# First rows and first weights in depth halves, and a first activation table ahead of them, in an eight-core two-layer encoder kernel

## The chip, the cores and the metric

One Trainium2 chip, eight of its cores. All cores run the same program on their own share of the sequence. The metric is the device time of the slowest core, in microseconds, as the median of several executions. Nothing is exchanged between cores, so each core's time is its own.

## The reference, cut to what matters

The reference is a two-layer encoder of width 1024 over 16 meta tokens and 1024 tokens. The first layer is a gated linear recurrence:

```python
q, f, i, g = jnp.split(x @ w_in, 4, axis=-1)
q = jax.nn.silu(q) * (A_DK ** -0.5)
fg = lb + (1.0 - lb) * jax.nn.sigmoid(f)      # forget gate, lower bound lb
k, v = 1.0 - fg, i
...
o = rms_norm(o, g_gain) * jax.nn.silu(g)      # g: the output gates
return o @ w_out
```

Then come a SwiGLU feed-forward block, a shared key and value projection, a second layer with sliding-window attention over those keys and values, and a second feed-forward block. Every block ends in a layer norm of alpha times the rows plus the block's output. Only the first products of the first layer are touched here: `x @ w_in` for the output gates `g` of heads 0 to 3.

## The kernel before, in words

**Tiles.** Each core owns 128 rows (tile 0) and works on a side tile of 80 rows (64 rows before its own and the 16 meta tokens, tile 1). In the first layer it also runs over seven history tiles of 128 rows (tiles 2 to 8), of which it needs the forget gates and values. The mixer runs in two groups of four heads (`NG = 2`), in each group the parts g, q, f, i in this order. A weight unit is 128 partitions by 1024 floats (512 KB): two depth tiles of 128 rows by 512 columns, so that four units make the full depth of 1024. The rows x0 are 512 KB, x1 320 KB.

**Exact products.** Every float32 operand is split in two float32r numbers. ScalarE copies the raw tile to the high part (L547, `split_hi`), VectorE subtracts it from the raw tile to give the low part (L556, `split_lo`; some later units on GpSimd), and each product is three matmuls: high by high (L585), high by low (L586), low by high (L587). For the q part and the own f part the weights stand still and both row tiles stream together (L720, L721).

**Queues and order.** `PIECES` lists the products in the order in which TensorE makes them, and `UNITS` the tiles to load in the order of their first use. SyncE (SP, `stream`, L495 to L521) issues the loads in that order into five raw buffers; a load waits until the low part of the buffer's earlier unit is made. `split_points` (L295) says at which places of ScalarE's and VectorE's programs which units are split; `FREE_AT` is the count of finished pieces after which a unit's high and low buffers may be written. In the first group the order of units is x0, g0 to g3 (short for the units of `("g", 0, k)`), x1, q0 to q3, x8 (history tile), f0 to f3, and six more history tiles. Point "start" splits x0, g0 to g3, x1, q0 and q1; point ("g", 0, 0) splits none; point ("g", 0, 1) splits q2, q3, x8, f0 and f1.

**The start of each engine.** GpSimd clears SQ (L1238). TensorE waits for that and runs nine float32 matmuls over it (`keep_clock`, L740; 18 records in the trace), then `mix_block` for g of tile 0, for g of tile 1, `heads_tensor` for q (L720), `bias_tensor` (L728 to L735), and the f tiles. ScalarE runs "start", then issues six small table loads (L873 to L878), then the SiLU of each g tile (L882), each followed by its split point; after the second it computes an exponential for the gates' lower bound (L886). VectorE runs the low parts of the same points and, behind those of ("g", 0, 1), `lower_bound` (L1125 to L1136): a subtraction (L1128), the wait for ScalarE's exponential, a reciprocal (L1130) and three small steps. `bias_tensor` reads what they leave:

```python
            pe.wait_ge(c_load, N_LOAD)
            nc.tensor.matmul(bank[5][0:BH, 0:VEC_W], tab[:, :], hot[:, :], ...)   # L731
            pe.wait_ge(c_lb, 6)                                                   # after L1136
            for j in range(2):
                m = nc.tensor.transpose(bank[4][:, ...], lrow[:, j, :], ...)      # L734
```

TensorE stands in `bias_tensor` between the q part and the first f tile (`mix_block`, first L585 on XRH).

Of the kernel before, what the change touches and what calls it, by code (L numbers as in the profile page):

```python
# [18 lines left out]
F32 = mybir.dt.float32  # L19
F32R = mybir.dt.float32r  # L20
ACT = mybir.ActivationFunctionType
ALU = mybir.AluOpType
# [5 lines left out]
KT = D // P  # L28
# [4 lines left out]
ROWS = [OWN, CHUNK + META]  # L33
# [17 lines left out]
TINY = 2.0 ** -64  # L51
# [14 lines left out]
RAW = 5  # L66
# [77 lines left out]
def product_blocks():  # L144
# [6 lines left out]
    for g in range(NG):  # L151
        for part in "gqfi":
            tiles = {"g": [0, 1], "q": ["w"], "f": F_TILES, "i": I_TILES}[part]
            for t in tiles:
                x = None if t == "w" else ("x", t) if t < 2 else ("x", t, g, part)
                panel((part, g, t), [(part, g, k) for k in range(4)], x)
# [46 lines left out]
for _n, (_name, _w, _x) in enumerate(PIECES):  # L203
    for _u in (_x, _w):
        if _u is not None:
            if _u not in LAST_USE:
                UNITS.append(_u)

            LAST_USE[_u] = DONE[_name] if _name[0] == "out" else _n + 1
UNIT_NO = {u: n for n, u in enumerate(UNITS)}  # L210
WEIGHTS = [u for u in UNITS if u[0] != "x"]
# [39 lines left out]
def raw_places():  # L251
    places, turn = [], []
    ends = [start for start, _ in RAW_STAGES[1:]] + [len(UNITS)]
    for (start, more), end in zip(RAW_STAGES, ends):

        oldest = (turn.index(places[-1]) + 1) % len(turn) if places else 0
        turn = [len(turn) + i for i in range(more)] + turn[oldest:] + turn[:oldest]
        places += [turn[i % len(turn)] for i in range(end - start)]
    return places


RAW_PLACE = raw_places()
RAW_TURN = [RAW_PLACE[:n + 1].count(RAW_PLACE[n]) for n in range(len(UNITS))]

# [30 lines left out]
def split_points():  # L295

    points = [("start", 0, None)]

# [62 lines left out]
def trunk(nc, A, out):  # L361
    ctx = ExitStack()
    with ctx:
        def sem(name):
            return ctx.enter_context(nc.semaphore(name))
# [109 lines left out]
        raw_loaded = [sem(f"raw_loaded{i}") for i in range(RAW_FROM[-1])]  # L475
        hi_done, gemm = sem("hi_done"), sem("gemm")

        lo_done, lo_done_pool = sem("lo_done"), sem("lo_done_pool")

        def wait_split(engine, n):  # L480

            engine.wait_ge(lo_done_pool if LO_POOL[n] else lo_done, LO_COUNT[n])

        def places(u):
# [8 lines left out]
            return XRH[n].rearrange("p k n -> p (k n)"), XRL[n].rearrange("p k n -> p (k n)"), KT * P  # L493

        def stream(sp):  # L495
            for n, u in enumerate(UNITS):
                place = RAW_PLACE[n]
                before = raw_before(n)
# [70 lines left out]
        def product(pe, name, xh, xl, rows, to, first=True, last=True, between=None):  # L569

            units = dict(BLOCKS)[name]
            for i, (w, x) in enumerate(units):
# [37 lines left out]

        MIX = [name for name, _ in BLOCKS if name[0] in "gfi" and len(name[0]) == 1 and name[2] != "w"]
        MIX_NO = {name: n for n, name in enumerate(MIX)}
# [127 lines left out]
        def mixer_tensor(pe):  # L742
# [126 lines left out]

        def mixer_scalar(act):  # L870
            split_hi(act, "start")

# [315 lines left out]

        def mixer_vector(dve):
            split_lo(dve, "start")  # L1190
            for g in range(NG):
# [1120 lines left out]
```

## Time and profile before

| | us |
|---|---|
| Median of 3 runs (lowest, highest) | 690.17 (687.81, 691.35) |
| The profiled execution's own time | 694.69 |
| Its span, slowest core (fastest core) | 691.9 (681.0) |
| TensorE busy in that span | 662.6 (96%) |
| VectorE, ScalarE, GpSimd busy | 465.5, 356.7, 123.0 |

How to read it: the span is from the first to the last instruction of the slowest core, and the time has 2.8 us around it. The median of the runs is 4.5 us below this one execution. TensorE is the busiest engine by far, so what counts is where TensorE stands idle, and what ends each of those stretches.

### The profile page before, as it was taken

The numbers are of one execution on the slowest core, as the hardware profiler recorded it, in microseconds if no ns is written. First come the engines' busy times: TensorE is split into PE (matmuls) and PEld (weight loads), VectorE is DVE, ScalarE is ACT, GpSimd is POOL, SyncE is SP. The second block draws the span as 40 slices with busy tenths as digits, with TensorE's granted clock in tenths as the row PEclk, the third lists the DMA queues.
The fourth block names the chain that finished last, engine by engine and source line by source line (L and its number), as shares of the span: only waits on it lengthen the run. The fifth ranks groups of instructions, "written<-read, shape, count | busy, mean of one in ns | idle before, by whom it ended". The sixth has DMA issues, their size and how long they took to land.

```text
span 691.9 us, 10939 instructions; the slowest of 8 cores (681.0 to 691.9 us)
## 1 busy us (share of the span) xinstructions
PE 662.6 (96%) x3450; PEld 550.1 (80%) x3450; DVE 465.5 (67%) x635; ACT 356.7 (52%) x519; POOL 123.0 (18%) x93
## 2 busy tenths in 40 slices
PE   7999989999999999999999999999999988899995
PEld 6779868887988778887677988899978766688884
DVE  3552477782843567767983777777675777877784
ACT  4651375554551556546433456554344664676661
POOL 0052530000452500003104000000018530300000
PEclk9999999999999999999999999999999999888887
DMA  8971379934641421268656897787724887999930
GB/s 235 271 212 61 122 112 155 209 112 122 176 130 40 136 99 63 91 150 256 194 172 222 235 310 225 227 233 218 223 75 124 302 275 247 314 338 324 329 119 31
DMA packets 35734, 129.53 MB, mean 187 GB/s; under 512 B 4080, under 2 KB 4288, under 8 KB 35680
## 3 DMA queue, kind: packets, MB, share of 16 engines
q1 hardware_dynamic: 32256, 116.73, 53.5%
q0 software_dynamic: 3008, 11.62, 9.1%
q10 hardware_dynamic: 416, 0.50, 0.3%
q8 instruction: 29, 0.48, 0.3%
q14 instruction: 25, 0.20, 0.1%
HBM read 124.50 MB, written 4.33 MB: 186 GB/s over the span
## 4 chain that ended last, share of the span: by engine, by line
PE 77%; DVE 8%; ACT 4%; issue 4%; DMA 3%; POOL 2%; DVEq 0%; ACTq 0%; SPq 0%; POOLq 0%
PE bank L585 13%; PE bank L587 12%; PE bank L586 12%; PE bank L1456 9%; PE bank L1559 5%; PE bank L1560 5%; PE bank L1561 5%; PE bank L1457 4%; DMA raw<-in_weights 3%; PE bank L720 3%; DVE WL L556 2%; PE bank L664 2%; PE bank L816 2%; ACT WH L547 2%; PE bank L721 1%
## 5 line engine op out<-in xcount | busy, mean ns | idle before, releaser
L556 DVE TENSOR_TENSOR WL<-raw,WH 128x1024 fp32r<-128x1024 f32 x144 | 178.8, 1289 | 62.4 <-ACT WH L547 62.1
L547 ACT ACTIVATE WH<-raw 128x1024 fp32r<-128x1024 f32 x156 | 155.1, 1049 | 13.5 <-DMA raw<-in_weights 12.8
L585 PE MATMUL bank<-WH,XB 128*128 128x512 f32 (+1 forms) x200 | 84.0, 420 | 6.8 <-DVE WL L556 4.6
L585 PE MATMUL bank<-WH,XRH 128*128 128x512 f32 x224 | 90.2, 403 | 0.3 <-issue 0.2
L587 PE MATMUL bank<-WH,XRL 128*128 128x512 f32 x224 | 88.8, 396 | 0.0
L586 PE MATMUL bank<-WL,XRH 128*128 128x512 f32 x224 | 88.8, 396 | 0.0
L1456 PE MATMUL bank<-XB,WH 128*128 128x416 f32 x288 | 87.3, 368 | 0.0
L586 PE MATMUL bank<-WL,XB 128*128 128x512 f32 (+1 forms) x200 | 81.6, 408 | 0.0
L587 PE MATMUL bank<-WH,XB 128*128 128x512 f32 (+1 forms) x200 | 81.5, 407 | 0.0
L556 DVE TENSOR_TENSOR XRL<-raw,XRH 128x1024 fp32r<-128x1024 f32 x28 | 36.7, 1315 | 57.5 <-ACT XRH L547 57.5
L1457 PE MATMUL bank<-XB,WL 128*128 128x208 f32 x288 | 74.3, 258 | 0.0
L1559 PE MATMUL bank<-WH,HWH 128*128 128x512 f32 (+1 forms) x132 | 55.0, 416 | 2.7 <-DVE HWL L1689 2.7
L1457 PEld LDWEIGHTS bank<-XB,WL 128*128 128x128 f32 x288 | 55.0, 191 | 0.4
L1456 PEld LDWEIGHTS bank<-XB,WH 128*128 128x128 f32 x288 | 54.1, 188 | 1.2
L1560 PE MATMUL bank<-WL,HWH 128*128 128x512 f32 (+1 forms) x132 | 54.2, 411 | 0.0
L1561 PE MATMUL bank<-WH,HWL 128*128 128x512 f32 (+1 forms) x132 | 54.2, 410 | 0.0
L585 PEld LDWEIGHTS bank<-WH,XB 128*128 128x128 f32 (+1 forms) x200 | 37.9, 190 | 19.2 <-issue 9.8
L1397 POOL TENSOR_TENSOR stat<-stat,minus_half 128x1 f32<-128x1 f32 (+1 forms) x6 | 6.4, 1065 | 249.6 <-DVE stat L1373 249.6
L587 PEld LDWEIGHTS bank<-WH,XRL 128*128 128x128 f32 x224 | 42.2, 188 | 10.2
L585 PEld LDWEIGHTS bank<-WH,XRH 128*128 128x128 f32 x224 | 42.2, 188 | 10.1 <-issue 0.8
L586 PEld LDWEIGHTS bank<-WL,XRH 128*128 128x128 f32 x224 | 42.3, 189 | 9.4
L587 PEld LDWEIGHTS bank<-WH,XB 128*128 128x128 f32 (+1 forms) x200 | 37.9, 189 | 11.0
(229 smaller groups left out, 1192.4 us busy)
## 6 DMA issues: line engine op xcount, KB each, us to landing
raw<-in_weights SPq DMA_DIRECT2D x156, 512.0 KB, 6.9
raw<-in_hist SPq DMA_DIRECT2D x28, 512.0 KB, 5.5
bias_raw<-in_weights SPq DMA_DIRECT2D x15, 512.0 KB, 10.1
out_raw<-in_weights SPq DMA_DIRECT2D x8, 512.0 KB, 9.6
bias_scratch<-AO POOLq DMA_DIRECT2D x1, 3712.0 KB, 41.2
R<-in_weights SPq DMA_DIRECT2D x7, 512.0 KB, 9.8
side_raw<-in_weights SPq DMA_DIRECT2D x6, 512.0 KB, 9.3
gainB<-in_ln_gain POOLq DMA_DIRECT2D x4, 512.0 KB, 6.0
```

Of the source, the lines that this page charges most:

```text
L547: nc.scalar.activation(hi, raw_of(u), ACT.Copy).then_inc(hi_done, 1)
L556: nc.vector.tensor_tensor(lo, raw_of(u), hi.bitcast(F32), ALU.subtract)\
L585: nc.tensor.matmul(to, sh, wh, start=one, stop=False)
L586: nc.tensor.matmul(to, sh, wl, start=False, stop=False)
L587: m = nc.tensor.matmul(to, sl, wh, start=False, stop=end)
L664: m = nc.tensor.matmul(bank[2][:, cols], FH[:, c, cols], VH[k % 2][:, cols], start=k == 0 and a == 0, stop=k == HIST - 1 and a == GROUP - ...
L720: nc.tensor.matmul(to[:, 0:2 * BOTH], WH[at][:, cols], XB[:, k, :], start=k == 0, stop=False)
L1456: nc.tensor.matmul(bank[m][:, 0:2 * BOTH], WH[at][:, cols], XB[:, k, :], start=k == 0, stop=False)
L1457: return nc.tensor.matmul(bank[m][:, 0:BOTH], WL[at][:, cols], XB[:, k, 0:BOTH], start=False, stop=k == KT - 1)
L1559: nc.tensor.matmul(to, sh, wh, start=j == 0 and k == 0, stop=False)
L1560: nc.tensor.matmul(to, sh, wl, start=False, stop=False)
L1561: m = nc.tensor.matmul(to, sl, wh, start=False, stop=j == FG - 1 and k == 1)
```

## The change

ScalarE waits for GpSimd's first memset and runs a one-element SiLU; `tiny` is therefore set before SQ. The rows x0, x1 and the weight unit g0 are loaded, and split into high and low, in two depth halves each, in the order x0 first half, x1 first half, g0 first half, g0 second half, x0 second half, x1 second half. The g products of the first group are made unit by unit, for tile 0 and tile 1 in turn. This moves x1 in the order of units from the sixth to the third place. Computed from the planner's lists: all units from the seventh on keep their order, buffers and split points, apart from q2, q3, x8 and f0, which move from point ("g", 0, 1) to point ("g", 0, 0); f1 stays at ("g", 0, 1).

```diff
@@ product_blocks
+            if (part, g) == ("g", 0):
+                for k in range(4):
+                    for t in tiles:
+                        panel((part, g, t), [(part, g, k)], ("x", t))
+                continue
@@ raw buffers and split points
+BEGIN = 3
 RAW_PLACE = raw_places()
-RAW_TURN = [RAW_PLACE[:n + 1].count(RAW_PLACE[n]) for n in range(len(UNITS))]
+RAW_TURN = [RAW_PLACE[:n + 1].count(RAW_PLACE[n]) + (RAW <= RAW_PLACE[n] < RAW + 6) - (RAW_PLACE[n] < BEGIN)
+            for n in range(len(UNITS))]
-    points = [("start", 0, None)]
+    points = [("begin", 0, BEGIN), ("start", 0, None)]
@@ trunk
+        BEGIN_PARTS = [(0, 0), (2, 0), (1, 0), (1, 1), (0, 1), (2, 1)]
...
+        def begin_stream(sp):
+            for i, (n, h) in enumerate(BEGIN_PARTS):
+                u = UNITS[n]
+                part, cols = begin_part(n, h)
+                src = A[f"x{u[1]}"] if u[0] == "x" else A["weights"][WEIGHT_NO[u]]
+                sp.dma_start(part, src[:, cols * h:cols * (h + 1)]).then_inc(raw_loaded[RAW + i], 16)
+
+        def begin_high(act):
+            for i, (n, h) in enumerate(BEGIN_PARTS):
+                act.wait_ge(raw_loaded[RAW + i], 16)
+                m = nc.scalar.activation(begin_places(n, h)[0], begin_raw(n, h), ACT.Copy)
+                if i < len(BEGIN_PARTS) - 1:
+                    m.then_inc(begin_hi, 1)
+                else:
+                    m.then_inc(hi_done, BEGIN)
+
+        def begin_low(dve):
+            for i, (n, h) in enumerate(BEGIN_PARTS):
+                last = i == len(BEGIN_PARTS) - 1
...
+                m = nc.vector.tensor_tensor(lo, begin_raw(n, h), hi.bitcast(F32), ALU.subtract)
+                if last:
+                    m.then_inc(lo_done, BEGIN)
+                else:
+                    m.then_inc(begin_lo, 1)
+
+        def begin_tensor(pe):
...
+            for k in range(2):
+                pe.wait_ge(begin_lo, 3 + k)
+                for t in range(2):
+                    m = pass_of(1, t, k, bank[t][0:ROWS[t], :], ROWS[t], k == 0)
+                    if k == 1:
+                        m.then_inc(gemm, 1)
+            for w in range(1, 4):
+                wait_split(pe, UNIT_NO[("g", 0, w)])
+                for t in range(2):
+                    for k in (2 * w, 2 * w + 1):
+                        m = pass_of(UNIT_NO[("g", 0, w)], t, k, bank[t][0:ROWS[t], :], ROWS[t], False)
+                    m.then_inc(gemm, 1)
+
         def stream(sp):
+            begin_stream(sp)
             for n, u in enumerate(UNITS):
+                if n < BEGIN:
+                    continue
@@ mixer_tensor
             for g in range(NG):
-                mix_block(pe, "g", g, 0)
-                if g > 0:
+                if g == 0:
+                    begin_tensor(pe)
+                else:
+                    mix_block(pe, "g", g, 0)
                     state_tensor(pe, g - 1, 0)
-                mix_block(pe, "g", g, 1)
+                    mix_block(pe, "g", g, 1)
@@ mixer_scalar, mixer_vector, mixer_gpsimd
         def mixer_scalar(act):
+            act.wait_ge(pads, 1)
+            nc.scalar.activation(set_row[0:1, 3:4], tiny[0:1, 0:1], ACT.Silu)
+            begin_high(act)
             split_hi(act, "start")
         def mixer_vector(dve):
+            begin_low(dve)
             split_lo(dve, "start")
         def mixer_gpsimd(pool):
+            nc.gpsimd.memset(tiny[:, :], TINY)
             nc.gpsimd.memset(SQ[:, :], 0.0).then_inc(pads, 1)
-            nc.gpsimd.memset(tiny[:, :], TINY)
```

`pass_of` makes the three matmuls of one depth tile, high by high, high by low, low by high.

## Rows read from the trace of the kernel before

**Rows 1.** The cores: span, and mean granted clock of TensorE.

```profile
core 0: 691.9 us, clock 0.969
core 1: 690.7 us, clock 0.968
...
core 7: 690.8 us, clock 0.972
```

**Rows 2.** Busy time of core 0 in stretches; then granted clock, DMA share, GB/s.

```profile
2.50:11.00 8.50, 6.20 (x17) 4.67 (x17) 2.36 (x2) 3.50 (x4) 0.00 (x0) 1.00 0.98 263
11.00:14.40 3.40, 3.39 (x8) 2.73 (x9) 2.34 (x2) 2.94 (x4) 0.00 (x0) 0.51 1.02 312
14.40:23.75 9.35, 9.35 (x42) 6.58 (x42) 4.52 (x5) 3.36 (x5) 0.00 (x0) 1.00 0.96 282
23.75:33.41 9.66, 9.66 (x65) 9.44 (x63) 6.05 (x6) 7.08 (x9) 0.00 (x0) 1.00 0.93 258
36.19:100.00 63.81, 62.50 (x297) 50.76 (x298) 29.65 (x35) 28.65 (x39) 29.30 (x23) 1.00 0.48 122
```

**Rows 3.** Timeline of core 0, TensorE from its start to the first f tile.

```profile
1.73 6.98 PE L740 MATMUL bank<-SQ 128*128 128x256 f32 x18 [1.73 <-POOL SQ L1238]
...
11.01 0.77 PE L585 MATMUL bank<-WH,XB 128*128 128x512 f32 x1 [2.31 <-DVE WL L556]
...
33.41 0.95 PE L731 MATMUL bank<-FH 32*16 32x464 f32 x2
35.76 0.26 PE L734 MATMUL bank<-const,FH 8*128 8x8 f32 x2 [1.40 <-DVE FH L1136]
36.19 0.47 PE L585 MATMUL bank<-WH,XRH 128*128 128x512 f32 x1 [0.18 <-issue]
```

**Rows 4.** Timeline of core 0, from f1's landing to the lower bound.

```profile
27.75 1.06 ACT L547 ACTIVATE WH<-raw 128x1024 fp32r<-128x1024 f32 x1 [0.31 <-DMA raw<-in_weights]
29.22 1.06 ACT L547 ACTIVATE WH<-raw 128x1024 fp32r<-128x1024 f32 x1 [0.41 <-DMA raw<-in_weights]
31.88 1.28 ACT L886 ACT_TABLE_LOAD   x1 [1.59 <-DVE FH L1128]
...
31.52 0.27 DVE L1128 TENSOR_TENSOR FH<-FH 8x128 f32<-8x128 f32 x1
```

**Rows 5.** DMA issues, the load of x0 alone: KB, us from issue (at 1.06) to landing.

```profile
raw<-in_x SPq DMA_DIRECT2D x1, 512.0 KB, 4.9
```

**Rows 6.** The chain of waits, core 0, the load of f1: start, us, what.

```profile
20.93 8.15 DMA raw<-in_weights
```

**Rows 7.** Timeline of core 0, ScalarE and VectorE in the first 22 us.

```profile
6.04 1.28 ACT L547 ACT_TABLE_LOAD   x1 [6.04 <-DMA raw<-in_x]
...
10.78 1.06 ACT L547 ACTIVATE WH<-raw 128x1024 fp32r<-128x1024 f32 x1 [1.44 <-DMA raw<-in_weights]
...
18.47 1.06 ACT L547 ACTIVATE WH<-raw 128x1024 fp32r<-128x1024 f32 x1 [0.59 <-DMA raw<-in_weights]
...
21.54 0.60 ACT L882 ACTIVATE GS<-bank 128x512 f32<-128x512 f32 x1 [2.00 <-PE bank L587]
...
9.65 1.22 DVE L556 TENSOR_TENSOR WL<-raw,WH 128x1024 fp32r<-128x1024 f32 x1
...
19.64 1.23 DVE L556 TENSOR_TENSOR WL<-raw,WH 128x1024 fp32r<-128x1024 f32 x1 [0.42 <-ACT WH L547]
```

**Rows 8.** Other cores, timeline: cores 1, 2, 7 at L734.

```profile
35.10 0.26 PE L734 MATMUL bank<-const,FH 8*128 8x8 f32 x2 [1.22 <-DVE FH L1136]
...
35.45 0.26 PE L734 MATMUL bank<-const,FH 8*128 8x8 f32 x2 [2.39 <-DVE FH L1136]
...
36.28 0.35 PE L734 MATMUL bank<-const,FH 8*128 8x8 f32 x2 [3.22 <-DVE FH L1136]
```

**Rows 9.** Core 1 behind L734, columns as in rows 2.

```profile
36.00:38.00 2.00, 2.00 (x6) 1.61 (x5) 2.00 (x3) 0.46 (x1) 0.81 (x2) 0.50 0.81 232
```

More of the change, by code:

```diff
@@ L209 @@
             LAST_USE[_u] = DONE[_name] if _name[0] == "out" else _n + 1
+UNITS_OF = {}
+for _name, _w, _x in PIECES:
+    UNITS_OF.setdefault(_name, []).append((_w, _x))
 UNIT_NO = {u: n for n, u in enumerate(UNITS)}
@@ L476, in trunk @@
         hi_done, gemm = sem("hi_done"), sem("gemm")
+        begin_hi, begin_lo = sem("begin_hi"), sem("begin_lo")
         lo_done, lo_done_pool = sem("lo_done"), sem("lo_done_pool")
@@ L493, in places, with begin_part, begin_places @@
             return XRH[n].rearrange("p k n -> p (k n)"), XRL[n].rearrange("p k n -> p (k n)"), KT * P
+        BEGIN_PARTS = [(0, 0), (2, 0), (1, 0), (1, 1), (0, 1), (2, 1)]
+        def begin_part(n, h):
+            u = UNITS[n]
+            cols = places(u)[2] // 2
+            return raw[RAW_PLACE[n]][:, cols * h:cols * (h + 1)], cols
+        def begin_places(n, h):
+            u = UNITS[n]
+            hi, lo, cols = places(u)
+            if u[0] == "x":
+                return hi[:, 4 * h:4 * h + 4, :], lo[:, 4 * h:4 * h + 4, :]
+            return hi[:, 512 * h:512 * (h + 1)], lo[:, 512 * h:512 * (h + 1)]
@@ new lines, in begin_raw @@
+        def begin_raw(n, h):
+            part, _ = begin_part(n, h)
+            return part.rearrange("p (k n) -> p k n", k=4) if UNITS[n][0] == "x" else part
+        def begin_stream(sp):
+            for i, (n, h) in enumerate(BEGIN_PARTS):
+                u = UNITS[n]
+                part, cols = begin_part(n, h)
+                src = A[f"x{u[1]}"] if u[0] == "x" else A["weights"][WEIGHT_NO[u]]
+                sp.dma_start(part, src[:, cols * h:cols * (h + 1)]).then_inc(raw_loaded[RAW + i], 16)
@@ new lines, in begin_high @@
+        def begin_high(act):
[10 more added lines that the diff above has]
+                if last:
+                    dve.wait_ge(hi_done, BEGIN)
+                else:
+                    dve.wait_ge(begin_hi, i + 1)
+                hi, lo = begin_places(n, h)
+                m = nc.vector.tensor_tensor(lo, begin_raw(n, h), hi.bitcast(F32), ALU.subtract)
+                if last:
+                    m.then_inc(lo_done, BEGIN)
+                else:
+                    m.then_inc(begin_lo, 1)
@@ new lines, in begin_tensor, with pass_of @@
+        def begin_tensor(pe):
+            def pass_of(n, t, k, to, rows, first):
+                w = PLACE[UNITS[n]]
+                wh, wl = WH[w][:, 512 * (k % 2):512 * (k % 2 + 1)], WL[w][:, 512 * (k % 2):512 * (k % 2 + 1)]
+                nc.tensor.matmul(to, XH[t][:, k, 0:rows], wh, start=first, stop=False)
+                nc.tensor.matmul(to, XH[t][:, k, 0:rows], wl, start=False, stop=False)
+                return nc.tensor.matmul(to, XL[t][:, k, 0:rows], wh, start=False, stop=k == KT - 1)
+            for k in range(2):
[10 more added lines that the diff above has]
+                    m.then_inc(gemm, 1)
@@ L569, in product @@
         def product(pe, name, xh, xl, rows, to, first=True, last=True, between=None):
-            units = dict(BLOCKS)[name]
+            units = UNITS_OF[name]
             for i, (w, x) in enumerate(units):
@@ L611, in trunk @@
                              "o_ao", "o_tr", "y_hi", "y_lo"))
-        MIX = [name for name, _ in BLOCKS if name[0] in "gfi" and len(name[0]) == 1 and name[2] != "w"]
+        MIX = list(dict.fromkeys(name for name, _ in BLOCKS if name[0] in ("g", "f", "i") and name[2] != "w"))
         MIX_NO = {name: n for n, name in enumerate(MIX)}
@@ L746, in mixer_tensor @@
             for g in range(NG):
-                mix_block(pe, "g", g, 0)
-                if g > 0:
+                if g == 0:
+                    begin_tensor(pe)
+                else:
+                    mix_block(pe, "g", g, 0)
                     state_tensor(pe, g - 1, 0)
-                mix_block(pe, "g", g, 1)
+                    mix_block(pe, "g", g, 1)
                 if g > 0:
```

## The prediction

> **What bounds the kernel now.** I began with the cores [rows 1], because the time is that of the slowest. Three cores lie within 1.2 us, at a mean clock of 0.97; which one is last changes easily. Then the busy time by stretches [rows 2]. The reader is to see two things. From 36.19 us on TensorE has work nearly all the time (62.50 of 63.81 us to 100 us), so what is won or lost before the first f tile at 36.19 reaches the end nearly whole. And from 2.5 to 33.4 us the DMA share is 0.93 to 1.02: the loads run at their limit of 258 to 312 GB/s all through the stretch that the change touches. Third, TensorE's timeline [rows 3]. It stands idle twice: 2.31 us before its first product at 11.01 us, waiting for the low part of g0, and 1.40 us before L734, waiting for the last step of the lower bound. The second wait decides, as it stands behind all g and q products. Fourth, what ends it [rows 4, 6]: f1 is issued at 20.93 us and lands 8.15 us later; ScalarE makes its high part from 29.22 us, VectorE its low part and then L1128 at 31.52 us, ScalarE loads another table at 31.88 us, and the last step lets L734 start at 35.76 us. From f1's high part to L734 are 6.5 us, none of them touched by the change. f1 itself is issued when the low part of q1 is done (19.64 + 1.23 = 20.87 us) [rows 7], and q1 is made when it lands at 18.47 us.
>
> **Part 1, the dummy SiLU.** ScalarE meets its first copy at 6.04 us, when x0 has landed, and only then loads its table for 1.28 us [rows 7]. With the dummy the load runs from about 1.6 us, under the wait for x0. Its cover is that wait of 6.04 us; without it, 1.28 us would be back. Removed in front of x0's high part: 1.3 us. GpSimd's swapped memset delays SQ by under 0.1 us; taken at nothing, since TensorE's warming matmuls cover it.
>
> **Part 2, loads and splits in halves.** SP issues six halves instead of three wholes. x0 lands 4.9 us after its issue [rows 5], at 5.96 us, when at 263 GB/s from 2.5 us its 0.52 MB would be moved by 4.5: so landing is 1.5 us behind the bytes. The three first halves are 0.26 + 0.16 + 0.26 = 0.69 MB: moved by 5.1, landed at 6.6 us. High and low of a half weight unit take about half of 1.06 and 1.22 us [rows 7]; with the handing over, ready at 7.9 us. TensorE is busy with the warming matmuls until 1.73 + 6.98 = 8.71 us [rows 3], so the first product starts at about 8.7 instead of 11.01 us: 2.3 us earlier. All six halves (1.38 MB) have landed by about 9.3 and are low by 10.2 us. The raw buffer of x0 comes free then, and g3 is issued at about 10.2 us where x1 was issued at 9.8. At that moment g1 and g2, 1.05 MB or 4 us of transfer, are under way, so the DMA engines do not run dry.
>
> **Part 3, unit by unit.** Before, 48 matmuls took from 11.01 to 23.75 us, 12.7 us, of which 3.4 us at a clock of 0.51 [rows 2]; at the full clock they take 12.7 - 1.7 = 11.0 us, 0.23 us each. g0 for both tiles, 12 matmuls, is 2.8 us: done at 11.5 us. g1 used to land third, behind 1.05 MB, at 10.78 us [rows 7]; now it is behind 1.38 MB, 0.33 MB more, 1.2 us at 263 GB/s: it lands at 12.0, is high at 13.1 and low at 14.4 us. TensorE waits 2.9 us for it. The remaining 36 matmuls take 8.3 us: g ends at 22.7 us at the full clock, or at 24.4 us if the clock falls in this gap as it did from 11.0 to 14.4 us. Before it was 23.75. So the 2.3 us are mostly given back at once: the twelve matmuls go ahead of the gap instead of behind it. With the unchanged 9.66 us of q [rows 2] TensorE comes to L731 at 32.4 to 34.1 us, where it came at 33.41.
>
> **Part 4, split points.** q2, q3, x8 and f0 now stand ahead of the SiLU of g's side tile. ScalarE's first SiLU stays at 21.54 us, since the six table loads behind q1 (18.47 us) hold its queue and q1 lands no earlier [rows 7]. Then q2 is high about 2.5 us sooner than before, and so f2 and f3 are issued sooner; neither is waited for at 36 us. f1's high part now has the SiLU of 0.60 us between f0's and its own: f0's starts at 27.75 and ends at 28.8 us [rows 4], the SiLU at 29.4, against 29.22 us before: +0.1 us, bounds 0 and +0.6 us.
>
> **The gate.** The bytes up to f1 are the same thirteen loads, 12 x 0.52 + 0.33 = 6.6 MB, and the DMA was not idle. f1's issue hangs on q1's low part, which hangs on q1's landing, eighth in both orders. So f1 lands at 29.1 us as before: 0. It cannot gain more than the DMA share leaves: at 288 GB/s throughout (the best single stretch has 312) against the 275 that rows 2 give on average up to 29.1 us, 26.6 us of transfer would shrink by 1.2 us; that is the bound on the good side. L734 therefore starts at 35.8 us, and TensorE waits there for 0.8 to 2.4 us.
>
> **The clock there.** This is what the longer wait can cost. Core 0 waits 1.40 us and keeps its clock [rows 3]. Cores 1, 2 and 7 wait 1.22, 2.39 and 3.22 us [rows 8], and core 1 runs at 0.50 from 36 to 38 us [rows 9]. Cores 2 and 7 are the useful ones: TensorE came to L731 early there, as the change would have it, and L734 still started at 35.45 and 36.28 us. The price of a fallen clock: 3.4 us at 0.51 [rows 2] lose 1.7 us. Bounds 0 and +1.7 us for a core; some cores pay already, so the slowest gains less than that. I take a quarter, +0.4 us.
>
> **Sum.** Table 0 (covered by the gate), g products 0 (same), f1's landing 0, SiLU in front +0.1 us (inside the reading), clock +0.4 us: about +0.4 us on a span of 691.9 us. The execution's own time of 694.69 would be 695.1; the median of the runs stands 4.5 us lower, and 690.17 + 0.4 gives 690.6 us. What this kernel's measurement can tell from no change is about 0.5%, 3.5 us.
>
> **Rival 1: the front of the work moves (faster).** If the gate moves with the start, because the loads flow more densely and f1 lands up to 1.2 us earlier, L734 starts at 34.6 us. Against it: the DMA share of 0.98 already from 2.5 to 11 us. For it: the SP queue is further ahead with g3, q0 and q1, which are issued together. 690.17 - 1.2 = 689.0 us. A gain over 3.5 us needs L734 at 32.3 us, so f1 landing at 25.6 us; that would want 316 GB/s on average, above every stretch of rows 2. Chance 0.25, of which 0.06 for over 0.5%.
>
> **Rival 2: halves are poor loads (slower).** The place is the head of the DMA queues: each half has rows of 2 KB or 1.3 KB where there were 4 KB or 2.6. If these 1.38 MB go at half the rate, 5.2 us at 263 GB/s become 10.5, and everything behind them, f1 too, lands 5.2 us later. It decides at once, as there is no slack in front of f1. L734 starts at 41.0 us; 690.17 + 5.2 = 695.4 us. No row of this trace shows a load with such short rows by itself, so half the rate is only a far bound. Against it: the 16 engines have four to five loads in hand all the time, which hides what a single one costs. Chance 0.06.
>
> The Trainium skill, DMA: Bandwidth & Descriptors (section Bandwidth), advises loads of 1 MiB or more and gives less of the peak to smaller ones, which speaks against this change. An estimate by that page's fit, with 2.0 us fixed for each load, would make the three added loads cost up to 6 us if nothing overlapped. The trace agrees only in part: x0's 1.5 us between bytes and landing were overlapped by the next load.
>
> **Rival 3: the dummy does not do what it says.** If the first copy has its own table load again, x0's high part starts 1.3 us later, first products at about 9.2 us, and g1's low part at 14.4 us is untouched. The time is the same 690.6 us. Chance 0.04.
>
> **How the numbers follow.** Forecast, gate unmoved: 0.65; rival 1 0.25; rival 2 0.06; rival 3 0.04. The likeliest gives 690.6 us. The range takes in the bound of rival 1 (689.0) and of the clock (+1.7 us, 691.9), each widened by what three runs of one kernel differ (1.2 us up, 2.4 us down from their median): 687.0 to 693.2 us. Rival 2 is left out. Faster by over 0.5%: 0.06. Slower by over 0.5%: 0.05, most of rival 2. Within: 0.89.
>
> **What would show it.** Right: no table load behind 5 us before the first copy; first product near 8.7 us; a wait of about 3 us for g1's low part; f1's landing at 29 us; L734 between 35.3 and 36.3 us with a longer wait than 1.40 us. Wrong, first half: g1 lands by 11 us and TensorE does not wait. Wrong, the gate: L734 before 34.8 us or after 37 us, or a first f tile that moves by more than 1 us. And if the first f tile stands still but the median moves by more than 3 us, the cause is outside this stretch, in the clock of the later stages.

## The result and the profile after

The changed kernel takes 707.09 us (median of 20 runs, 691.70 to 751.78), the kernel before 690.05 us (median of 20, 686.01 to 753.04). In 13 of the changed kernel's 20 executions, the profiled one among them, and in some of the kernel before, cores of a die ran for a long stretch at a lower granted clock (cores 2 and 3 below: 0.81 from 40 to 150 us), so the ratio goes by the other executions alone: 1.0061, 95% interval [1.004, 1.0082]. That is 4.2 us on 690.05: slower by a little more than the 0.5% that I called the limit of this measurement, where I had forecast 0.4 us.

The cores of the profiled execution. What follows is core 0 against core 0 of [rows 2 to 7].

```profile
core 0: 687.1 us, clock 0.989
...
core 3: 704.0 us, clock 0.948
```

Core 0's span is shorter than the 691.9 us before, although its products come 2.6 us later at 39 us and still 4.4 us later at 375 us: in the profile before, its granted clock was 0.81 from 600 to 680 us, here 1.00. So the change is read from the times at which products start, not from these spans.

TensorE's timeline, core 0, in the stretches that answer to [rows 3] (L562 makes the first products, L672 the f products; L818 and L821 are the L731 and L734 of before, L807 is the L720):

```profile
9.53 0.47 PE L562 MATMUL bank<-WH,XB 128*128 128x512 f32 x1 [1.58 <-DVE WL L551]
13.55 0.47 PE L562 MATMUL bank<-WH,XB 128*128 128x512 f32 x1 [1.02 <-DVE WL L643]
...
38.49 0.35 PE L821 MATMUL bank<-const,FH 8*128 8x8 f32 x2 [5.09 <-DVE FH L1228]
38.83 0.77 PE L672 MATMUL bank<-WH,XRH 128*128 128x512 f32 x1
```

The first product starts 1.5 us sooner than before, as the change means it to. The wait that decides, in front of the lower bound's transpose, has grown from 1.40 to 5.09 us, and the first f product starts at 38.83 instead of 36.19 us. It is not core 0 alone: over the eight cores the first f product starts at 35.0 to 38.6 us before (median 36.1) and at 36.2 to 40.4 us after (median 38.9). By these medians 2.8 of the 4.2 us are there. With cores 2 and 3 left out it is 3.2 us (median 39.3), and where TensorE begins the own f part, three history tiles later, it is 3.9 us (54.1 before, 58.0 after). From there to 190 us the distance stays at 3.9 us, so nearly the whole loss is made before 58 us.

ScalarE's timeline, core 0, its high parts and what each waited for (L537 the six halves, L634 whole units g1, g2, g3, q0):

```profile
1.70 1.28 ACT L961 ACT_TABLE_LOAD   x1 [1.70 <-POOL SQ L1332]
...
7.96 0.63 ACT L537 ACTIVATE WH<-raw 128x512 fp32r<-128x512 f32 x1 [1.78 <-DMA raw<-in_weights]
...
11.02 1.06 ACT L634 ACTIVATE WH<-raw 128x1024 fp32r<-128x1024 f32 x1 [0.41 <-DMA raw<-in_weights]
12.25 1.06 ACT L634 ACTIVATE WH<-raw 128x1024 fp32r<-128x1024 f32 x1 [0.17 <-DMA raw<-in_weights]
16.17 1.06 ACT L634 ACTIVATE WH<-raw 128x1024 fp32r<-128x1024 f32 x1 [2.86 <-DMA raw<-in_weights]
19.04 1.06 ACT L634 ACTIVATE WH<-raw 128x1024 fp32r<-128x1024 f32 x1 [1.81 <-DMA raw<-in_weights]
```

The reader is to see the step between g2 at 12.25 and g3 at 16.17 us: g1 and g2 land earlier than I had computed, then nothing lands for 3.9 us. The next three views say why: VectorE's last low part of the six halves (10.37 + 1.09 = 11.46 us), SP's issue of g3 and the two loads behind it, and the stretches of core 0, columns as in [rows 2].

```profile
10.37 1.09 DVE L551 TENSOR_TENSOR XB<-raw,XB 128x512 fp32r<-128x512 f32 x2
```

```profile
11.54 1.28 SPq L608 DMA_DIRECT2D raw<-in_weights  x3
```

```profile
4.00:6.00 2.00, 2.00 (x6) 1.61 (x5) 0.27 (x1) 0.92 (x2) 0.00 (x0) 1.00 0.47 78
7.00:11.00 4.00, 2.42 (x11) 1.61 (x10) 1.93 (x4) 2.21 (x4) 0.00 (x0) 1.00 1.03 404
10.00:14.00 4.00, 2.98 (x13) 1.92 (x13) 3.27 (x5) 2.73 (x4) 0.00 (x0) 1.00 0.60 210
11.00:13.00 2.00, 1.53 (x7) 0.82 (x5) 1.27 (x3) 1.81 (x2) 0.00 (x0) 1.00 0.24 72
...
38.00:40.00 2.00, 1.51 (x5) 1.29 (x6) 1.89 (x4) 1.05 (x2) 1.04 (x2) 0.50 0.23 94
40.00:44.00 4.00, 4.00 (x12) 3.14 (x11) 3.89 (x8) 1.17 (x1) 0.20 (x1) 0.56 0.73 226
```

The same stretches of core 0 in the kernel before:

```profile
4.00:6.00 2.00, 2.00 (x6) 1.64 (x5) 0.00 (x0) 0.00 (x0) 0.00 (x0) 1.00 1.09 262
10.00:14.00 4.00, 2.99 (x7) 2.45 (x8) 2.80 (x3) 2.76 (x3) 0.00 (x0) 0.62 0.96 316
```

SP issues g3 at 11.54 us, when g1 has landed and g2 is about to. From 10 to 14 us the DMA share is 0.60, where it was 0.96 before: the load queue has run dry. There is another hole from 4 to 6 us (0.47, 78 GB/s; before 1.09, 262 GB/s). The bytes tell the two apart. The first hole is made up, as the DMA moves 404 GB/s from 7 to 11 us: by 10 us core 0 has moved 1.94 MB, as much as before (in the median of the cores 0.43 MB are missing at 6 us and 0.19 at 10). The second is not: by 14 us it is 2.78 against 3.20 MB, by 18 us 3.70 against 4.28. And behind the long wait the clock is at its lower level, 1.2 GHz, from 38 to past 42 us. In the chain of waits, core 0, the late load reaches on to q1, issued at 12.44 us and high at 21.39 instead of 18.47 us:

```profile
12.44 8.87 DMA raw<-in_weights
```

### The profile page after: what moved, and what is told of

Its sections match the earlier page's. It is cut to its first block, busy times and chain, and to the rows that moved or that the text cites. A ratio compares the mean times of both kernels' runs of the same rounds, so it can differ in the third digit from the quotient of the medians.

```text
span 704.0 us, 10951 instructions; the slowest of 8 cores (683.3 to 704.0 us)
## 1 busy us (share of the span) xinstructions
PE 671.4 (95%) x3450; PEld 561.0 (80%) x3450; DVE 463.9 (66%) x638; ACT 359.4 (51%) x523; POOL 123.9 (18%) x93
## 4 chain that ended last, share of the span: by engine, by line
PE 80%; DVE 6%; DMA 4%; issue 4%; ACT 3%; POOL 1%; DVEq 0%; SPq 0%; ACTq 0%; POOLq 0%
PE bank L672 13%; PE bank L674 13%; PE bank L673 13%; PE bank L1549 8%; PE bank L1652 4%; PE bank L1653 4%; PE bank L1654 4%; DMA raw<-in_weights 4%; PE bank L1550 4%; PE bank L807 3%; PE bank L905 2%; PE bank L751 2%; ACT WH L634 2%; DVE WL L643 1%; PE bank L808 1%
## 5 line engine op out<-in xcount | busy, mean ns | idle before, releaser
L634 ACT ACTIVATE WH<-raw 128x1024 fp32r<-128x1024 f32 x155 | 154.9, 1050 | 22.6 <-DMA raw<-in_weights 19.6
L672 PE MATMUL bank<-WH,XRH 128*128 128x512 f32 x224 | 95.0, 424 | 0.0
L673 PE MATMUL bank<-WL,XRH 128*128 128x512 f32 x224 | 93.5, 418 | 0.0
L674 PE MATMUL bank<-WH,XRL 128*128 128x512 f32 x224 | 93.5, 417 | 0.0
L1549 PE MATMUL bank<-XB,WH 128*128 128x416 f32 x288 | 87.3, 368 | 0.0
L672 PE MATMUL bank<-WH,XB 128*128 128x512 f32 (+1 forms) x184 | 75.7, 411 | 3.9 <-DVE XB L1519 2.1
L674 PE MATMUL bank<-WH,XB 128*128 128x512 f32 (+1 forms) x184 | 73.7, 400 | 0.0
L673 PE MATMUL bank<-WL,XB 128*128 128x512 f32 (+1 forms) x184 | 73.4, 399 | 0.0
L1549 PEld LDWEIGHTS bank<-XB,WH 128*128 128x128 f32 x288 | 54.1, 188 | 1.2
L674 PEld LDWEIGHTS bank<-WH,XRL 128*128 128x128 f32 x224 | 45.9, 205 | 10.2
L672 PEld LDWEIGHTS bank<-WH,XRH 128*128 128x128 f32 x224 | 46.1, 206 | 9.5
L673 PEld LDWEIGHTS bank<-WL,XRH 128*128 128x128 f32 x224 | 46.0, 205 | 9.4
L672 PEld LDWEIGHTS bank<-WH,XB 128*128 128x128 f32 (+1 forms) x184 | 33.8, 184 | 14.9 <-issue 6.6
L807 PE MATMUL bank<-XB,WH 128*128 128x416 f32 x128 | 41.7, 388 | 0.0
```

The costliest lines, as they stand in the source:

```text
L634: nc.scalar.activation(hi, raw_of(u), ACT.Copy).then_inc(hi_done, 1)
L672: nc.tensor.matmul(to, sh, wh, start=one, stop=False)
L673: nc.tensor.matmul(to, sh, wl, start=False, stop=False)
L674: m = nc.tensor.matmul(to, sl, wh, start=False, stop=end)
L807: nc.tensor.matmul(to[:, 0:2 * BOTH], WH[at][:, cols], XB[:, k, :], start=k == 0, stop=False)
L1549: nc.tensor.matmul(bank[m][:, 0:2 * BOTH], WH[at][:, cols], XB[:, k, :], start=k == 0, stop=False)
```

## The experiments

Theory A: the change lets go of its first three raw buffers only when the sixth half is split, so the loads of g3, q0 and q1 go out late, the queue runs dry, and all later loads, f1 among them, are late at the lower bound. Rivals: the halves are poor loads (B), the dummy (C), the order (D), no effect of a late load at all (E), the f weights rather than the lower bound as the gate (F). All ratios are to the kernel before on the same chip, with their 95% intervals. "First f" is the median over the cores of one profiled execution; before it is 36.1 us. Runs 1 and 2, whose time is that of the kernel before, have 36.9 and 36.8, so a difference of less than 1 us in it says nothing by itself.

**1. The dummy alone.**

```diff
         def mixer_scalar(act):
+            act.wait_ge(pads, 1)
+            nc.scalar.activation(set_row[0:1, 3:4], tiny[0:1, 0:1], ACT.Silu)
             split_hi(act, "start")
```

> The kernel before with the one-element SiLU and the swapped memset alone. Theory A (the loads set the first f tile, and the changed kernel lost because its load queue ran dry behind the sixth half): the table load leaves ScalarE's path, first product at about 9.7 us instead of 11.0, the load of x1 goes out 1.3 us earlier, first f tile between 35 and 36.5 us, time within 0.2% of before. Rival B (the loads in halves with short rows are slow in themselves): says the same of this kernel. Rival C (the dummy is what hurts, by a table load at a bad moment): first f tile at 38 us or later and 0.4 to 0.8% slower.

Measured: 0.9999 [0.9983, 1.0015], first f 36.9 us, above the 36.5 of A's range and well below C's 38. C is out. A's first product at 9.7 us did not come: on core 0 it is at 10.64 us, because x0 is high at once (5.56 us) but g0 lands no sooner.

```profile
5.56 1.06 ACT L547 ACTIVATE XB<-raw 128x1024 fp32r<-128x1024 f32 x1 [2.36 <-DMA raw<-in_x]
8.11 1.06 ACT L547 ACTIVATE WH<-raw 128x1024 fp32r<-128x1024 f32 x1 [1.50 <-DMA raw<-in_weights]
```

**2. The order alone**, whole loads and splits, each buffer free at its own low part.

```diff
+            if (part, g) == ("g", 0):
+                for k in range(4):
+                    for t in tiles:
+                        panel((part, g, t), [(part, g, k)], ("x", t))
+                continue
@@ mixer_tensor
+                if g == 0:
+                    unit_by_unit(pe)
```

> The kernel before with the g products unit by unit and x1 third in the order of loads, all loads and splits whole, no dummy. Each buffer is free when its own low part is made, so the load of g3 waits for x0 alone, at about 9.8 us. Theory A: no dry stretch between 10 and 14 us (DMA share above 0.85), first f tile within 0.7 us of before's 36.1 us (median over the cores), ratio 0.998 to 1.002. If the order itself were the cause (rival D: x1 and the unit-by-unit products come in front of what is needed): first f tile at 38 us or later, 0.4 to 0.8% slower.

Measured: 1.0015 [0.9995, 1.0035], first f 36.8 us, DMA share from 10 to 14 us 0.98 or more (median of the cores). No dry queue and no clear loss: D does not explain the result, though a small loss, below the change's interval, is not excluded.

**3. Whole loads in the changed kernel.** The splits stay in halves, the buffers are still let go late.

```diff
-            for i, (n, h) in enumerate(BEGIN_PARTS):
+            for i, n in enumerate((0, 2, 1)):
...
-                sp.dma_start(part, src[:, cols * h:cols * (h + 1)]).then_inc(raw_loaded[RAW + i], 16)
+                sp.dma_start(raw[RAW_PLACE[n]][:, 0:cols], src).then_inc(raw_loaded[RAW + i], 16)
```

> The changed kernel with x0, x1 and g0 loaded whole again (three loads in that order); the splits stay in halves, and the loads of g3, q0 and q1 still wait for the sixth low part. Theory A: still slow, 0.3 to 0.8% above before, g3's load goes out at 10.5 to 12 us, a stretch of DMA share below 0.7 between 11 and 14 us, first f tile at 37.5 us or later. Rival B (short rows): back to before, first f tile within 0.7 us of 36.1 us.

Measured: 1.006 [1.004, 1.0079], as slow as the change; first f 40.0 us. B alone would have given the time back. That the halves cost nothing does not follow, as the late release costs more here: the stretches of core 0 are these.

```profile
10.00:12.00 2.00, 0.97 (x4) 0.78 (x5) 1.81 (x3) 2.00 (x5) 0.00 (x0) 1.00 0.46 180
12.00:14.00 2.00, 2.00 (x10) 1.27 (x9) 1.95 (x4) 1.38 (x2) 0.00 (x0) 1.00 0.23 49
```

SP issued g3 at 12.57 us here, later than the 10.5 to 12 us expected, and the hole is deeper (0.23). What makes it is not slow loads: none was issued before 12.57 us.

**4. Two more buffers in the changed kernel.** g3 and q0 land in two tiles of the level products, which are empty until about 60 us.

```diff
+RAW_ONCE = RAW_FROM[-1]
 RAW_PLACE = raw_places()
+RAW_PLACE = RAW_PLACE[:RAW] + [RAW_ONCE, RAW_ONCE + 1] + RAW_PLACE[RAW:-2]
@@ trunk
+        raw += [x[:, :] for x in E]
```

> The changed kernel with two more raw buffers, used once each, for g3 and q0 (buffers of the level products that are empty until about 60 us), so that those loads wait for nothing. Theory A: DMA share above 0.85 between 10 and 14 us, q1's high part at 18.5 us or sooner against 19 to 21.4, first f tile at 36 us or sooner, ratio 0.994 to 1.000 to before. Rival B (short rows): the halves still take as long; first f tile at 37.5 us or later, ratio 1.003 or more.

Measured: 1.0017 [1.0005, 1.0029], above the 0.994 to 1.000 expected; first f 36.05 us. The hole from 10 to 14 us is gone (below), and with it 0.44 of the 0.61%. The hole from 4 to 6 us is still there (63 GB/s on core 0), but its bytes are made up: 0.52 against 0.92 MB by 6 us, 4.34 against 4.28 MB by 18 us. What the last 0.17% is was open at this point.

```profile
4.00:6.00 2.00, 2.00 (x6) 1.61 (x5) 0.00 (x0) 0.22 (x1) 0.00 (x0) 1.00 0.46 63
10.00:12.00 2.00, 1.88 (x8) 1.49 (x9) 1.67 (x3) 1.59 (x3) 0.00 (x0) 1.00 1.03 369
12.00:14.00 2.00, 1.24 (x6) 0.59 (x6) 1.23 (x1) 1.43 (x2) 0.00 (x0) 1.00 0.96 270
```

**5. A late release in the kernel before**, nothing else.

```diff
-                    wait_split(sp, before)
+                    wait_split(sp, max(before, 2))
```

> The kernel before, with nothing of the change, but the loads of x1 and q0 wait until g1's low part is made (about 13.2 us) instead of x0's and g0's (9.7 and 10.9 us). Theory A (loads run dry when the first buffers come free late): DMA share falls below 0.7 in 12 to 16 us, the first f tile moves to 38 us or later (median over the cores), ratio 1.003 to 1.008. Rival E (the loss of the changed kernel comes from its halves, order or matmuls, a late load is caught up by faster transfers): first f tile within 0.7 us of before, ratio 0.998 to 1.002.

Measured: 1.0039 [1.0021, 1.0056], first f 38.8 us. On core 0 x1 is issued at 12.46 instead of 9.81 us, and the same hole appears:

```profile
12.00:14.00 2.00, 2.00 (x6) 1.57 (x5) 1.91 (x3) 1.42 (x2) 0.00 (x0) 0.50 0.26 45
14.00:16.00 2.00, 2.00 (x10) 1.63 (x10) 0.93 (x1) 0.48 (x1) 0.00 (x0) 0.99 1.00 385
```

At 385 GB/s behind the hole the transfers go fast for two us, but the loss is not made up (3.99 against 4.28 MB by 18 us). A late release is enough by itself, without half loads, order or dummy; E is out.

**6. An earlier release in the changed kernel.**

```diff
-                    wait_split(sp, before)
+                    if before < BEGIN - 1:
+                        sp.wait_ge(begin_lo, 5 - before)
+                    else:
+                        wait_split(sp, before)
```

> The changed kernel, but the loads of g3 and q0 wait for the fifth and the fourth low part instead of the sixth. Theory A: g3's load goes out about 0.6 us sooner (10.8 instead of 11.4 us) and the loss shrinks in proportion, by about a fifth: ratio 1.003 to 1.006, first f tile 0.3 to 0.8 us sooner than in the changed kernel. Rival (what counts is not when the buffers come free): ratio as the changed kernel, and this cannot be told from the low end of theory A by the time alone.

Measured: 1.0045 [1.0028, 1.0062], first f 38.4 us, 0.4 us sooner. On core 0 g3 is issued at 11.00 instead of 11.54 us. Ratio and start lie in A's ranges, but the interval takes in the changed kernel's 1.0061 and 0.4 us cannot be told from none, so this run decides nothing.

**7. TensorE kept busy in the wait.**

```diff
+            for _ in range(5):
+                nc.tensor.matmul(bank[4][:, 0:WARM_W], SQ[:, 0:P], SQ[:, 0:WARM_W], start=True, stop=True)
             pe.wait_ge(c_lb, 6)
```

> The changed kernel with five matmuls over zeros between L818 and the wait at L821 (about 3.9 us of the 3 to 5.4 us wait). If a fallen clock behind the long wait is part of the loss: the granted clock stays at 1.0 from 36 to 44 us and the ratio falls by about 0.2% against the changed kernel, to 1.003 to 1.005. If not: ratio 1.005 to 1.008 as before, with the clock at 1.0 or not.

Measured: 1.0057 [1.0035, 1.0078], first f 39.3 us. Inconclusive: the five matmuls took 2.42 us instead of 3.9. On core 7 1.48 us of idle time were left behind them and the clock stayed up from 36 to 44 us; on core 0 2.70 us were left and it fell all the same.

```profile
36.00:38.00 2.00, 0.21 (x1) 0.00 (x0) 1.16 (x2) 1.99 (x4) 0.00 (x0) 1.00 1.02 242
38.00:40.00 2.00, 1.09 (x4) 0.97 (x5) 1.79 (x5) 1.50 (x2) 0.63 (x1) 0.56 0.61 248
```

**8. The bound's wait moved behind the first f tile**, changed kernel.

```diff
                 heads_tensor(pe, "q", g)
-                if g == 0:
-                    bias_tensor(pe)
@@ F_TILES
                         mix_block(pe, "f", g, t)
+                    if b == 0 and g == 0:
+                        bias_tensor(pe)
@@ VectorE, ahead of the f tiles, and behind the low parts of ("f", 0, 8)
-                if g == 0:
-                    bounds_vector(dve)
...
+                    if b == 0 and g == 0:
+                        bounds_vector(dve)
```

> The changed kernel with the two bias and bound steps of TensorE moved behind the first f tile (and VectorE's copy of the bounds with them), so that the lower bound no longer stands in front of the f products. Theory A with the gate as I read it: the wait of 3 to 5 us at L821 goes, the first f product starts at 33.5 to 36 us and is held in part by f2's and f3's low parts (37 to 39 us), net gain 1.5 to 3 us on the changed kernel: ratio to before 1.001 to 1.004. Rival F (the f weights' own landing is the limit, the lower bound only stands beside it): ratio 1.004 or more, the wait moves whole to the f tile's units.

Measured: 1.0076 [1.0047, 1.0105]. The first f product starts at 32.9 us in the median, sooner than the 33.5 to 36 us expected, and TensorE then waits for its units, longest for f2 (the last PE line). Core 0, with ScalarE and VectorE:

```profile
33.85 0.47 PE L672 MATMUL bank<-WH,XRH 128*128 128x512 f32 x1 [0.71 <-DVE WL L643]
41.56 0.76 PE L672 MATMUL bank<-WH,XRH 128*128 128x512 f32 x1 [3.51 <-DVE WL L643]
```

```profile
36.54 1.28 ACT L978 ACT_TABLE_LOAD   x1 [1.60 <-DVE FH L1220]
37.83 0.31 ACT L978 ACTIVATE FH<-FH 8x128 f32<-8x128 f32 x1
38.05 1.99 ACT L634 ACTIVATE WH<-raw 128x1024 fp32r<-128x1024 f32 x2
...
40.06 0.21 DVE L1228 TENSOR_SCALAR FH<-FH 8x128 f32<-8x128 f32 x1
40.21 2.34 DVE L643 TENSOR_TENSOR WL<-raw,WH 128x1024 fp32r<-128x1024 f32 x2
```

By its ratio this is rival F's outcome, but not by its mechanism. f2 and f3 had landed: ScalarE makes their high parts at 38.05 us without a wait for the DMA. What holds them is the bound's chain itself, which the edit took out of TensorE's way only. Its exponential still stands ahead of f2's high part, its last step (40.06 us) ahead of f2's low part; the longest wait is 3.5 us on five more cores too. So the edit moved the wait from L821 to f2 and did not take it away. Run 14, further down, moves the chain on all engines, and the changed kernel comes back to the time of the kernel before.

**9 to 12. The lower bound ahead of x0, and buffers for the kernel before.** In 9, 10 and 12 the bound's chain stands in front of everything:

```diff
         def mixer_scalar(act):
+            for i in range(2):
+                act.dma_start(lrow[:, i, :], A["lb_logits"]).then_inc(c_row, 16)
+            act.wait_ge(c_lb, 1)
+            nc.scalar.activation(lrow[:, 3, :], lrow[:, 2, :], ACT.Exp).then_inc(c_lb, 1)
@@ mixer_vector
+            lower_bound(dve)
@@ mixer_gpsimd
             pool.wait_ge(c_lb, 6)
+            pool.wait_ge(c_vec, 1)
```

> The kernel before with the lower bound's chain (two 4 KB loads, one exponential, five small VectorE steps) done ahead of x0's split, while ScalarE and VectorE wait for x0; GpSimd's scratch stores keep their place by a wait for L731. Theory A with the gate as I read it (f1's landing plus the 6.5 us chain to L734): the wait at L734 goes, the first f product starts at 33.3 to 34.8 us instead of about 36.1, and is then held a little by f2's and f3's low parts; ratio 0.995 to 0.999. Rival F (the f weights are the limit, as the run with the bound moved behind the first f tile suggests): the first f product is early, but the waits come back at f1 to f3, ratio 0.999 to 1.002.

> The changed kernel with the same early lower bound (the exponential takes the place of the dummy SiLU). Theory A: the dry load queue still delays q0, q1 and f0 to f3 by 2 to 3 us; first f product at 34 to 37 us, held by f1 to f3; ratio 1.000 to 1.004, and slower than the kernel before with the early bound by 0.3 to 0.7%. If the changed start were a gain once the bound is out of the way (rival 1 of the prediction): at least as fast as the kernel before with the early bound, ratio below 0.998.

> The kernel before with two more raw buffers, used once each, for x1 and q0, and nothing else. The load queue of before never runs dry (DMA share 0.93 and more), so theory A expects little: q1 is high at 17.5 to 18.5 us as before, first f tile within 0.7 us of before, ratio 0.998 to 1.001. If more loads in hand were worth something in themselves: first f tile 1 us or more earlier, ratio below 0.998.

> The kernel before with the early lower bound and the two buffers for x1 and q0. Theory A: as with the early bound alone, within 0.15%; ratio 0.995 to 0.999. If buffers and bound only help together: 0.2% or more below the early bound alone.

Measured: 1.0004 [0.9985, 1.0022] (9), 1.0025 [1.0009, 1.004] (10), 1.0006 [0.9983, 1.0028] (11), 1.0019 [0.9996, 1.0041] (12). Run 11 is as A says: a queue that does not run dry gains nothing from two more buffers, so what run 4 gave back is put down to the hole. Run 10 lies in its range, but only 0.2% above run 9, where 0.3 to 0.7 were expected. Runs 9 and 12 missed their ranges; VectorE in run 9 shows why. The 4 KB tables, issued beside SP's first loads, landed at 5.59 us, and x0's low part had to wait for the whole chain, until 9.62 us against 8.50 before. So x0's buffer came free late, and the queue ran dry here too (DMA share from 10 to 14 us 0.41 to 0.88, before 0.86 to 1.03):

```profile
5.59 0.28 DVE L1127 TENSOR_TENSOR FH<-FH 8x128 f32<-8x128 f32 x1 [5.59 <-DMA FH<-in_lb_logits]
...
9.62 1.20 DVE L556 TENSOR_TENSOR XB<-raw,XB 128x1024 fp32r<-128x1024 f32 x1
```

In run 12 the queue stayed full (0.92 to 1.01), but its first product starts at 11.9 to 13.4 us over the cores, before at 9.8 to 11.6. Runs 9, 10 and 12 thus mix two effects, so the chain was then laid into gaps.

**13 to 18. The lower bound in gaps.** The subtraction stands behind g0's low part, the exponential behind x1's high part (g2's in the changed kernel), the rest behind q1's low part.

```diff
+            split_hi(act, "hi1")
+            act.wait_ge(c_lb, 1)
+            nc.scalar.activation(lrow[:, 3, :], lrow[:, 2, :], ACT.Exp).then_inc(c_lb, 1)
+            split_hi(act, "hi2")
@@ mixer_vector
+            split_lo(dve, "lo1")
+            bound_first(dve)
+            split_lo(dve, "lo2")
+            lower_bound(dve)
```

> The kernel before with the lower bound's steps laid into gaps: loads of 4 KB at the start, L1128's step behind g0's low part, the exponential behind x1's high part, the rest behind q1's low part, so that x0's and g0's splits are not delayed (the run with the bound ahead of x0 delayed the first product by 1 to 2 us). Theory A: first product at 10 to 11 us as before, L734 without a wait, first f product at 33 to 34.8 us; if the bound's chain is the gate, ratio 0.995 to 0.998. Rival F (f1 to f3 themselves are the next limit right behind): waits of 1 to 3 us in sum at the f products' units, ratio 0.998 to 1.001.

> The changed kernel with the lower bound in gaps likewise (the exponential behind g2's high part, while g3 is still on its way). Theory A: the queue still runs dry at 11 to 14 us, f1 to f3 come 2 to 3 us later than in the kernel before, the wait moves from L821 to them; ratio 1.001 to 1.005. Rival 1 (with the bound away the earlier first product counts): ratio below that of the kernel before with the bound in gaps.

> The changed kernel with whole loads of x0, x1, g0 and the two more buffers for g3 and q0. Against the same with halves (1.0017): if short rows have a price of their own (the 78 to 139 GB/s from 4 to 6 us), DMA at 4 to 6 us is back above 200 GB/s and the ratio at 1.000 or below, first f tile 0.5 us or more sooner. Theory A, that the halves cost nothing in themselves: ratio 1.000 to 1.003, the first f tile at 35 to 36.5 us either way, the first product later by 0.5 to 1 us.

> The changed kernel with two more buffers and the lower bound in gaps: the queue doesn't run dry, and nothing of the bound stands in front of the f products. If both readings hold, this is the version in which the change's earlier start can count: first f product at 32 to 34 us, ratio 0.993 to 0.998. If the total transfer up to f1 to f3 is the limit all the same (rival F): ratio 0.998 to 1.002, waits at f1 to f3.

> The changed kernel with whole loads, two more buffers and the lower bound in gaps. Theory A (three separate losses: late release, short rows, the bound's chain): first product at 10.5 to 11.5 us, no wait at L821, first f product at 33.5 to 35 us, waits of TensorE from 13 to 60 us below 2.5 us in sum; ratio 0.994 to 0.998, as good as the best so far or better. If the limit behind is f1 to f3 (rival F): no better than the version without the bound in gaps (0.9986), with waits at the f products' units.

> The kernel before with two more buffers and the lower bound in gaps, nothing of the change. Theory A: the gain of the bound in gaps (0.9977) stays and the buffers add little, 0.9955 to 0.998; within 0.15% of the changed kernel with the same additions, since the order of the first units is worth little either way. If the change's order is worth something once its costs are gone: this one at least 0.2% above e17.

| | kernel | ratio to before | first f, us |
|---|---|---|---|
| 13 | before, bound in gaps | 0.9977 [0.9954, 0.9999] | 34.5 |
| 14 | changed, bound in gaps | 1.0001 [0.998, 1.0022] | 33.8 |
| 15 | changed, whole loads, two buffers | 0.9986 [0.9956, 1.0016] | 35.4 |
| 16 | changed, bound in gaps, two buffers | 0.9971 [0.9947, 0.9995] | 33.5 |
| 17 | changed, all three | 0.9989 [0.9968, 1.0011] | 34.3 |
| 18 | before, bound in gaps, two buffers | 0.9993 [0.997, 1.0015] | 33.7 |

With the bound in gaps the wait at L734 is gone in both kernels. The kernel before gains 0.23%; the changed one comes back to 1.0001, below the 1.001 expected at least, so the bound's chain was what carried the late loads to the end, for the greater part. TensorE's waits in run 14 are 1.4 to 5.0 us in sum from 13 to 60 us, against 0.4 to 2.6 in run 13: for g1 (0.9 to 1.7 us, seven cores), for a history tile's low part at 47 to 50 us (up to 2.0), and for a small table (up to 1.9, three cores); only two cores wait for an f unit, 0.7 and 0.9 us. In run 15 the DMA moves 220 GB/s from 4 to 6 us on core 0 (before 262, changed kernel 78, run 4 63), and on core 0 0.2 us of waits are left from 13 to 60 us:

```profile
4.00:6.00 2.00, 2.00 (x9) 1.72 (x8) 0.17 (x1) 0.63 (x1) 0.00 (x0) 1.00 0.89 220
```

So the halves do make a slow stretch of two us; whether by their rows or by their number and size no run separates. In the time it is small and not shown: the intervals of run 4 (1.0017) and run 15 (0.9986) overlap from 1.0005 to 1.0016, and the two stand on different chips. 17 against 18, 0.9989 and 0.9993, says that the change's order is worth nothing that can be told once its costs are gone. 17 and 18 both missed the range expected of them (0.998 and below). The three gains do not add up: 17 is no better than 13 or 16, and the intervals of 13 to 18 all overlap. Runs 13 and 16 are 0.2 to 0.3% faster than the kernel before, which is below what I called the limit of this measurement.

## Why the prediction was wrong, point by point

**Held.** The reading of what bounds the kernel: TensorE's wait for the lower bound stands behind all of the change and sets the first f product, and f1's landing sets that. The table load left the path (1.70 us). The twelve products went ahead of a gap instead of behind it: a wait of 1.02 us for g1, where I had 2.9, as g1 was there 1 us sooner and the twelve products ended 1 us later, having started at 9.53 instead of 8.7 us. TensorE came to L818 at 32.46 us, inside the 32.4 to 34.1 forecast, and it was worth nothing, as forecast.

**Failed: "the DMA engines do not run dry", and with it "f1 lands at 29.1 us as before: 0".** I had g3 issued at 10.2 us with g1 and g2, 4 us of transfer, still under way. Measured: the sixth low part ends at 11.46 us, the issue is at 11.54, g1 is high from 11.02 and g2 from 12.25 us. Two sizes were off, both the wrong way. The release came 1.3 us late: the halves landed later than 0.69 MB at 263 GB/s gives (g0's first half at 7.96 instead of 6.6 us), as the DMA moved 78 GB/s from 4 to 6 us. And the cover ended 1.8 us early: after g1 at 12.0 us, g2 was due 2 us behind it, at 14.0, and was there at 12.2, as the DMA moved 404 GB/s from 7 to 11 us, where I had 263 throughout. Of 3.8 us of cover between g3's issue and g2's landing 0.7 were left, and with the 4.5 us that g3 took from issue to landing the hole was 3.9 us. The forecast had also left out that a new load does not fill the queue at once: after the issue at 11.54 us the DMA share was 0.24 from 11 to 13 us. q1 was high at 21.39 instead of 18.47 us, so f1 was issued late; its high part started at 31.95 instead of 29.2 us, and L821 at 38.49 instead of 35.8, beyond the 37 us that I had named as the sign of a wrong gate. I had named no rival for it: rivals 1 and 2 both let the queue be full. Run 5 shows the mechanism by itself, run 3 without half loads, and run 4 takes it away.

**The clock.** Forecast 0 to +1.7 us per core, taken as +0.4. With a wait of 5.09 us the lower level lasted from before 38 to past 42 us on core 0. By its stretches above, from the first f product at 38.83 us to 44 us, 0.5 x 1.17 + 0.44 x 4.0 = 2.3 us were lost. But some cores paid before too, as the prediction said: in the ten us behind its first f product a core had a granted clock of 0.71 to 1.00 before (mean 0.85) and of 0.76 to 0.86 on the six cores without 2 and 3 after (mean 0.82). That is 0.3 us more in the mean, near the 0.4 I had, and it is not what made the loss. Run 7 could not test it, since it did not keep the clock up on all cores.

**The range.** Its lower end was added up wrong: 689.0 less 2.4 us is 686.6, not 687.0 us. It changes nothing, as the miss is at the other end.

**Rival 2** had the right place and a price that was too high: the halves did slow the head of the queue, over two us, not at half the rate through 10.5 us. The Trainium skill, DMA: Bandwidth & Descriptors (section Bandwidth), advises loads of 1 MiB or more, and by its fit for one load issued from GpSimd (section Anatomy of one DMA), 2.0 us fixed for each, an estimate for three added loads is up to 6 us if nothing overlaps. The trace agrees that halves move less at the head of the queue, 78 against 262 GB/s from 4 to 6 us, but not with a price near 6 us: by 10 us core 0 had moved as many bytes as before, and run 15 against run 4 gives 0.3%, 2 us, with intervals that overlap.

**Rival 1**, a gain from a front that moves, could not come as long as the bound stood there. Runs 13 and 16 to 18 show that it would have been small: with the bound out of the way the changed order is not better than the old one by anything that can be told.

## What to carry to other kernels

When a change ties several buffers' release to one later event, work out when the next load goes out and how many bytes are under way at that moment, with an error of a microsecond on either side; and reckon with bytes that move faster than their mean rate: here 3.8 us of cover shrank to 0.7. A slow stretch while loads are queued can be made up (the hole from 4 to 6 us was); a stretch in which nothing is queued was not, neither in the change nor in run 5. A start that is made faster in front of a gate moves nothing; look for the gate first. And when a gate is moved, look on every engine whose program it stands in: taken out of TensorE's way alone, it came back at f2 (run 8).

## What the runs showed of the hardware

Loads in halves, with rows of 2 KB and 1.3 KB, moved 56 to 158 GB/s from 4 to 6 us (all cores of the changed kernel and of run 4), where whole loads in the kernel before moved 197 to 381 GB/s. Behind a hole the same queue moved 385 GB/s for two us (run 5) and 342 (run 3), and 404 for four us behind the slow stretch of the halves (333 to 404 over six cores), against 258 to 312 in the stretches of [rows 2]. Two loads of 4 KB, issued from 1.06 us on ScalarE's queue beside SP's large ones, took until 5.6 us on core 0 and 4.8 to 7.4 us over the cores (run 9). Ahead of a fallen clock TensorE's idle time can be short: core 1 before was idle for 1.22 us in front of L734 and its granted clock was 0.50 from 36 to 38 us, while core 0 was idle for 1.40 us and kept 1.00.
